# Four more chunks of a modulation product moved from TensorE in the attention to VectorE in the first projections

## The diff under test

Twelve chunks are given to VectorE instead of eight, and the attention multiplies twelve instead of sixteen. `GIVEN_IN` says how many given chunks VectorE takes in each of the ten panels, after the split for the next panel and before it empties the banks of its own. The eighth panel takes one more, the last takes four instead of one. The order of the first seven is as before.

```diff
-GIVEN = 8
-GIVEN_IN = (0, 0, 0, 0, 1, 1, 2, 1, 2, 1)
+GIVEN = 12
+GIVEN_IN = (0, 0, 0, 0, 1, 1, 2, 2, 2, 4)
```

## The program it belongs to

```python
def gated_mixer(h, w_in, b_gate, ...):
    proj = h @ w_in                      # 256 x 1024 times 1024 x 5120
    ...
    out_a = diff_attention(qa, ka, va, lam, lam_init, subln_w)
    out_b = chunk_band_attention(qb, kb, vb, rel_bias)
    merged = gates[:, :, 0] * (out_a @ w_branch_a) + gates[:, :, 1] * (out_b @ w_branch_b)
    return merged @ w_out

def second_block(x, c, ada_w, ada_b, ...):
    c_act = jax.nn.silu(c)
    for layer in range(DEPTH_2):
        mod = c_act @ ada_w[layer] + ada_b[layer]     # 1 x 1024 times 1024 x 6144
        ...
```

## Where the time went without the edit

| what | us |
|---|---|
| median time, three runs | 1840.67 |
| the profiled execution's own time | 1841.64 |
| its span in the trace | 1839.8 |
| TensorE busy | 1741.2 (95%) |
| VectorE busy | 780.5 (42%) |
| ScalarE busy | 504.0 (27%) |
| projections, first product to last | 19.8 to 137.7 |
| attention, first to last unit | 139.5 to 188.0 |
| experts | from about 250 on, at 427 GB/s from memory |

### One profiled run, no edit

The page is one execution under the profiler, slowest core; times in us unless marked ns, Lnnn a source line. Parts: engine busy times, 40 slices in busy tenths (PEclk is TensorE's granted clock), DMA queues, the critical chain, the costliest instruction groups (busy, mean ns, idle before and its releaser), DMA issues. The chain is left out here.

```text
span 1839.8 us, 23822 instructions
## 1 busy us (share of the span) xinstructions
PE 1741.2 (95%) x9717; PEld 1065.8 (58%) x9718; DVE 780.5 (42%) x1131; ACT 504.0 (27%) x648; POOL 88.4 (5%) x101
## 2 busy tenths in 40 slices
PE   6999999999999988999899988999999999999999
PEld 6874763343333332333233332596799988569998
DVE  6976642211221212212121212567854467766454
ACT  4426411000110000001000000534644453555442
POOL 8400000000000000000000000202000000000000
PEclk9999999999999999999999999999999999999999
DMA  8879899999999999999999999864475535776551
GB/s 290 290 270 336 316 403 428 427 427 427 427 427 427 428 428 427 428 427 428 427 427 428 427 429 427 319 216 150 160 236 192 189 139 183 282 268 209 191 193 48
DMA packets 134512, 598.12 MB, mean 325 GB/s; under 512 B 17472, under 2 KB 17632, under 8 KB 109584
## 3 DMA queue, kind: packets, MB, share of 16 engines
q1 hardware_dynamic: 126912, 591.45, 81.1%
q10 hardware_dynamic: 6704, 3.15, 0.6%
q0 software_dynamic: 800, 2.11, 0.4%
HBM read 595.58 MB, written 1.11 MB: 324 GB/s over the span
## 5 line engine op out<-in xcount | busy, mean ns | idle before, releaser
L176 DVE TENSOR_TENSOR wl<-raw,wh 128x2048 fp32r<-128x2048 f32 x125 | 285.7, 2316 | 78.9 <-ACT wh L170 78.7
L170 ACT ACTIVATE wh<-raw 128x2048 fp32r<-128x2048 f32 x126 | 237.0, 1915 | 162.1 <-PE banks L218 101.1
L1548 DVE COPY hid<-banks 128x512 f32<-128x512 f32 x32 | 22.1, 691 | 504.1 <-PE banks L1495 504.1
L253 PE MATMUL banks<-xth,wh 128*128 128x256 f32 x800 | 224.7, 281 | 5.1 <-DVE xtl L691 3.7
L253 PE MATMUL banks<-xtl,wh 128*128 128x256 f32 x800 | 223.9, 280 | 0.0
L253 PE MATMUL banks<-xth,wl 128*128 128x256 f32 x800 | 223.9, 280 | 0.0
L1495 PE MATMUL banks<-moe_halves,xs 128*64 128x512 f32 x832 | 188.8, 599 | 10.4 <-DMA moe_halves<-in_w_exp_in 10.4
L253 PEld LDWEIGHTS banks<-xth,wh 128*128 128x128 f32 x800 | 150.9, 189 | 6.7 <-issue 5.4
L253 PEld LDWEIGHTS banks<-xth,wl 128*128 128x128 f32 x800 | 150.9, 189 | 0.0
L253 PEld LDWEIGHTS banks<-xtl,wh 128*128 128x128 f32 x800 | 150.7, 188 | 0.2
L1495 PEld LDWEIGHTS banks<-moe_halves,xs 128*64 128x64 f32 x832 | 56.6, 137 | 128.5 <-issue 102.6
(11 more groups left out here) (409 smaller groups left out, 2309.0 us busy)
## 6 DMA issues: line engine op xcount, KB each, us to landing
moe_halves<-in_w_exp_in SPq DMA_DIRECT2D x52, 2048.0 KB, 41.1
raw<-in_mlp_w SPq DMA_DIRECT2D x64, 1024.0 KB, 6.3
moe_left<-in_w_exp_in SPq DMA_DIRECT2D x26, 2048.0 KB, 38.4
raw<-in_w_exp_in SPq DMA_DIRECT2D x25, 2048.0 KB, 42.3
moe_halves<-in_w_exp_out SPq DMA_DIRECT2D x24, 2048.0 KB, 43.3
raw<-in_ada_w SPq DMA_DIRECT2D x38, 1024.0 KB, 7.6
moe_gates<-in_w_exp_in SPq DMA_DIRECT2D x13, 2048.0 KB, 40.9
raw<-in_w_exp_out SPq DMA_DIRECT2D x13, 2048.0 KB, 41.3
```

Source lines behind the costliest of these rows:

```text
L170: act.activation(c.wh[:, slot], c.raw[:, slot], ACT.Copy).then_inc(c.high_ready, 1)
L176: dve.tensor_tensor(c.wl[:, slot], c.raw[:, slot], c.wh[:, slot].bitcast(F32), ALU.subtract).then_inc(c.low_ready, 1)
L253: mm = pe.matmul(out, w[:, slot, k, cols], x[:, k0 + k, :], start=first and k == 0 and j == 0 and b % 2 == 0, stop=last and k == CK - 1 an ...
L1548: dve.tensor_copy(c.hid[:, 1, :], c.bank[hid_banks(c, par) + 1]).then_inc(it.up_kept, 1)
```

## Forecast, written ahead of the run

The prediction took TensorE to pace the attention and VectorE's work and late loads to delay the projections' last panel: +5.0 - 2.8 = +2.2 us, giving 1842.9 us, 8 times in 10 between 1840.6 and 1846.0.

## Timing with the edit

Run time stayed within half a per cent, up by 0.18%.

The changed kernel takes 1843.64 us (median of 20 runs, 1840.94 to 1845.71); the kernel before takes 1840.73 us beside it (20 runs, 1838.53 to 1844.62). The ratio is 1.0018, with a 95% interval of 1.0012 to 1.0024: slower by 2.2 to 4.4 us. The time lies inside the predicted range, 1840.6 to 1846.0 us.

A forecast was written before the change was run, and what follows sets the result against it.

The forecast's parts named there:

- The delay of 5.0 us: Last projections panel: VectorE's added chunks and late loads end the emptying near 144, so the attention begins about 5 us later.
- SyncE ends the block: End of the projections: SyncE's last ring loads and norm columns, issued behind the fourth load, end near 144.5 us.
- The attention 2.8 us shorter: Attention: four chunks fewer take at most 4.0 us off TensorE; part becomes waiting for ScalarE's copy, leaving 2.8 us.
- The step that failed: Ahead of the attention: TensorE's gap of some 6 us could cost a stretch at the lower clock; not in the sum.
- Passed on whole: Behind the attention: the sum of +2.2 us reaches the total undiminished, since merge and experts follow in order.

## Afterwards

### Why the prediction was right, and by which sum

The prediction forecast 1842.9 us, +2.2 by two terms: the last panel delays the attention by 5.0 us, and the attention gets 2.8 us shorter. Measured were 1843.64 us, +2.9.

**The main cause is the last panel of the projections.** VectorE multiplies four chunks there before it empties the last banks, and cannot do so in the time that TensorE's last panel leaves. With those four chunks left out and as few chunks in the attention as in the changed kernel, the program took 1837.88 us: they cost 5.8 us, twice the 2.9 us by which the program without them is faster than before (1840.73 - 1837.88).

**The delay of 5.0 us: right.** The attention's first scores came at 144.84 instead of 139.52 us, 5.3 later. The prediction split it into VectorE's work, which would stick out by about 3 us, and loads that come late because two buffers serve four chunks. Both were there. It put the end of the third and fourth chunk at 139.4 and 142.5 us; they ended near 138.4 and 142.3. With the last two loads taken away, and all twelve chunks still multiplied, the emptying of the last banks began at 139.87 instead of 142.25 us (137.78 before), and the whole took 1839.52 us. So of the 4.5 us by which the emptying came late, 2.1 are VectorE's work and 2.4 the loads; counted in each trace from the eighth panel's emptying it is 2.3 and 2.5. The late loads with what hung on them (SyncE, the clock) are worth 4.1 us of the time.

One term was left at nothing without being named: the eighth panel's extra chunk makes TensorE add one sum more, of 1.05 us, between its products of the eighth and the ninth panel. With no chunk in the last panel this alone put the last emptying 1.2 us back, counted from the eighth panel's. In the changed kernel it hides behind VectorE's waits for loads, which end later still; so of the 2.3 us of VectorE's work only 1.2 stand out beyond TensorE's own later end. The prediction counted 3 us for that work, as it took only the 6.4 us of idle time and not the 1.15 that VectorE waited for its one load there. No run takes this sum away by itself.

**SyncE ends the block: right in the changed kernel; what it is worth alone stays open.** The prediction said that the norm columns (the gains of the second block's norms), issued behind the fourth load, hold SyncE until about 144.5; it ended at 144.39, and the scores began 0.45 us later, 2.59 behind the start of the emptying instead of 1.74. That makes the rest of the 5.3. But with those columns loaded in rows, in 0.92 us for the last two instead of 8.07, the scores came only 0.2 us sooner behind the emptying: in that one execution the clock was already at 0.50, and TensorE's last sum, 1.92 us instead of 1.04, ended nearly as late.

**The attention 2.8 us shorter: right.** The prediction said that of the 4.0 us of four chunks a part turns into the wait for ScalarE's copy. At full clock (without the last two loads) it took 46.23 us from the first scores to the transposes behind the attention, instead of 49.06, 2.8 less. Three of the steps without a chunk take 2.24 us on average instead of 3.1 (0.87 each, 2.6 together); in the fourth, TensorE waits 0.69 us for ScalarE's copy, and all but these three gave back only 0.2.

**The step that failed is the clock.** The prediction said that the gap ahead of the attention could cost a stretch at the lower clock, and left that out of its sum. Waiting for the last chunk and for the block's end, TensorE worked 1.04 of the 4 us up to 144, and its granted clock was then 0.50, the lower of its two levels (1.2 and 2.4 GHz), for 144 to 150 us. The attention took 47.83 us instead of the 46.23 at full clock: 1.6 us, nearly all of it between the first scores and the first mixing (8.35 us instead of 6.79). With four wide products in the gap the clock was 1.00 there and the attention took 46.26 us. The Trainium skill (TensorE: Matmul & The Clock Gate, Part 1: The HAM clock gate) says that the clock is halved or full by how busy TensorE has been lately; the windows here agree, with 0.50 behind the gap and 1.00 where it was filled.

**Passed on whole: nearly.** The three terms, 5.3 - 2.8 + 1.6, make the +4.1 us that the traces have at the transposes behind the attention (192.67 against 188.58 us). The last combination of the experts still starts 1174.6 - 1170.7 = 3.9 us late, though loads from memory pace that stage: they too start later, the first of its loop by 265.7 - 261.6 = 4.1 us. At the end it is 2.9 us, in the medians and in the two spans. So the prediction's total came closer than its sum deserved, by luck: a term of 1.6 us was missing, and 1.2 us of the lateness were gone again by the end, which it didn't foresee. From those transposes to the end the trace of before took 1651.2 us, and all traces with twelve chunks but one (with 32 small products in the gap) 1650.0 to 1650.5; with a single trace of before, whether that is the change or chance stays open.

### What to carry to other kernels

Idle time of an engine in a stage can be filled only as far as the inputs reach it in time: with two buffers, a chunk of 3.1 us and a load of 5.2, VectorE waited for three of the four loads in the last panel, and the time that stuck out stood ahead of everything behind it. Before work is put ahead of the last step of a block, count what else waits behind it in program order, here the emptying and SyncE's remaining issues, and what it hands to another engine, here a sum of 1.05 us for TensorE. And give a gap that opens on TensorE a price of its own: here the next six us ran at half clock, which cost 1.6 us.

### What was not expected of the hardware

With 32 small products (64 matmul records) more in TensorE's program, to fill the gap ahead of the attention, TensorE stood still for 4.16 us some 1,000 us later, in code that the edit had left alone; its clock fell behind that (0.57 from 1188 to 1194 us), and from the transposes behind the attention to the end the traced execution, the slowest of five, took 7.1 us more (1657.1 against 1650.0 us). All five runs of that kernel, 1850.67 to 1854.33 us, lie above every run of the others. The instruction queue carried one packet more; the link is argued, not shown.

Two norm loads of 1,024 numbers each in columns took SyncE 8.07 us; the same two in rows took 0.92 us. The single load right ahead of them took 0.72 us in columns and 0.87 in rows, so the columns alone are not it: the time shows only on the loads behind the first.

The clock fell once without a long gap: with the last panel's chunks left out, TensorE idled 1.78 us ahead of the attention instead of the 0.80 of before, and the granted clock was 0.50 from 142 to 144 us.
